# Expert passes of a mixture-of-experts layer, taken one expert or one pair of experts at a time

## The edit

A pass is now a pair of experts: 22 tiles and 66 pieces, four passes. The tiles stay as they are. The selection matrix has 256 columns, 128 for each expert, and one product of the gather has all 256; the gathered rows go through four banks in turn (eight evictions instead of four). The low part of the gathered rows lies where the norm rows are, so the rows of the last norm are loaded after its last use. In the middle of a pair the first expert's output is evicted and scattered, with no gather there. The slots of the weight loads go 0, 1, 2 in turn over the pair, the last tile in slot 1. The cut diff:

```diff
@@ plan
+PAIRED = 2 * MT
+PASSES = EXPERTS // 2
+EXTRA_PASSES = (EXTRA + 1) // 2
-    for j in range(MT):
+    for j in range(PAIRED):
-MOE_SLOT = [j % MSLOTS for j in range(MT)]
+MOE_SLOT = [j % MSLOTS for j in range(PAIRED - 1)] + [1]
@@ memory
-        XGH = me("gathered_hi", [P, KT, P], F32R)
-        XGL = me("gathered_lo", [P, KT, P], F32R)
-        DI = me("dispatch", [P, NT, P], F32R)
+        XGH = me("gathered_hi", [P, KT, 2, P], F32R)
+        XGL = Region(gb_at, gb_at + 8192)("gathered_lo", [P, KT, 2, P], F32R)
+        DI = me("dispatch", [P, NT, 2, P], F32R)
-        RING = ["dve"] * 4 + ["act"] * 2 + ["dve"] * 2 + ["act"] * 2
-        RING_ACT0, RING_DVE0, RING_ACT, RING_DVE = 4, 2, 4, 6
+        RING = ["dve"] * 8 + ["act"] * 4 + ["dve"] * 4 + ["act"] * 2
+        RING_ACT0, RING_DVE0, RING_ACT, RING_DVE = 6, 4, 6, 12
+        def gather_bank(r):
+            return bank[(5, 6, 4, 1)[r % 4]]
@@ PE, gather
-                for r in uses:
-                    if p is NONE_BEFORE and r == 6:
+                for r in range(8, 16):
+                    if p is NONE_BEFORE and r == 12:
                         pe.wait_ge(x2_split, 1)
-                    src = XH if r < 6 else XL
-                    if r >= 6 or p is not NONE_BEFORE:
-                        pe.wait_ge(*ring_count(p, r - 2))
-                    b = ring_bank(r)
-                    for d in range(4):
-                        for t in range(NT):
-                            at = D * t + P * (4 * (r % 2) + d)
-                            last = mm(b[:, P * d:P * d + P], src[:, at:at + P], DI[:, t, :], d == 0 and t == 0, t == NT - 1)
+                    if r >= 12:
+                        pe.wait_ge(*ring_count(p, r - 4))
+                    elif r < 10 and p is not NONE_BEFORE:
+                        pe.wait_ge(*ring_count(p, r - 2))
+                    src = XH if r < 12 else XL
+                    for d in range(2):
+                        for t in range(NT):
+                            at = D * t + P * (2 * (r % 4) + d)
+                            last = mm(gather_bank(r)[:, 2 * P * d:2 * P * d + 2 * P], src[:, at:at + P],
+                                      DI[:, t, :, :].rearrange("p e c -> p (e c)"), d == 0 and t == 0, t == NT - 1)
                     last.then_inc(ring2_ready, 1)
@@ ACT, expert
-                for j in range(MT + 1):
-                    upto = GU_AT[j] + MPIECES if j < MT else PP
+                for j in range(PAIRED + 1):
+                    upto = GU_AT[j] + MPIECES if j < PAIRED else PP
+                    if j == MT + 1:
+
+                        act.wait_ge(piece_used, p * PP + (NF + DOWN_AT[MT - 1] + 1))
+                        act.wait_ge(cur_ready, p * 2 + 2)
+                        out_hi()
                     hi_parts(p, done, max(upto - 1, done))
@@ DVE, expert
-                for j in range(MT + 1):
-                    if j in (2, 3):
-
-                        dve.wait_ge(ring_dve, p * RING_DVE + RING_DVE0)
-                        scattered(p, (0, 1) if j == 2 else (2, 3))
+                for j in range(PAIRED + 1):
+                    if j == MT + 1:
+                        out_lo(p, 1)
+                    if j % MT in (2, 3) and j < PAIRED:
+
+                        first = 4 * (j // MT) + 2 * (j % MT - 2)
+                        dve.wait_ge(ring_dve, p * RING_DVE + (RING_DVE0 + 4 * (j // MT)))
+                        scattered(p, (first, first + 1))
@@ loads, behind the last pass
+            sp.wait_ge(piece_used, n_extra * PP + (NF + PP * (PASSES - 1) + GU_AT[PAIRED - 1] + 2))
+            sp.wait_ge(ring_dve, n_extra * (RING_DVE + 4) + LAST_DVE)
             rows_done(sp, 2)
             rows_of(3)
```

More of the change, by code:

```diff
@@ L302, in program @@
         CBP = me("weight_of_pass", [P, NT, NP])
-        NUI = me("extras_int", [P, 4], I32)
-        CPC = me("combine_of_slot_tok", [P, NT])
-        CWN = me("slot_weight_next", [P, 1])
+        NUI = me("extras_int", [P, 8], I32)
+        CPC = me("combine_of_slot_tok", [P, NT, 2])
+        CWN = me("slot_weight_next", [P, 2])
         CWC = me("slot_weight", [P, 1])
@@ L444, in program @@
         RING_AT, RING_BEFORE = plan_ring(PP)
-        DOWN_AT = {j: pass_pieces.index((j, 2)) for j in range(MT)}
-        GU_AT = {j: pass_pieces.index((j, 0)) for j in range(MT)}
+        DOWN_AT = {j: pass_pieces.index((j, 2)) for j in range(PAIRED)}
+        GU_AT = {j: pass_pieces.index((j, 0)) for j in range(PAIRED)}
         last_use = {}
@@ L705, in _, with pass_loads @@
             sp.dma_start(RTH[:, :, :], router[0].rearrange("(k p) e -> p k e", p=P)).then_inc(router_in, 16)
-            def pass_loads(p, e):
+            def pass_loads(p, first, second):
                 w = exp_gate_up[0].rearrange("e (k p) (g c) -> e p k g c", p=P, g=2)
@@ L714, in pass_loads @@
                     s = MOE_SLOT[m]
+                    e, own = (first, m) if m < MT else (second, m - MT)
                     before = [x for x in range(m) if MOE_SLOT[x] == s]
@@ L718, in pass_loads @@
                     else:
-                        last = max(x for x in range(MT) if MOE_SLOT[x] == s)
+                        last = max(x for x in range(PAIRED) if MOE_SLOT[x] == s)
                         sp.wait_ge(lo_done, NF + PP * (p - 1) + at[last] + split_pieces)
@@ L1398, in _, with gather @@
             mm(bank[0][:, 16:24], ONE[:, :], SEL[:, 1, :], False, True).then_inc(rank_ready, 1)
-            def gather(p, uses):
-                for r in uses:
-                    if p is NONE_BEFORE and r == 6:
+            def gather(p):
+                for r in range(8, 16):
+                    if p is NONE_BEFORE and r == 12:
                         pe.wait_ge(x2_split, 1)
-                    src = XH if r < 6 else XL
-                    if r >= 6 or p is not NONE_BEFORE:
+                    if r >= 12:
+                        pe.wait_ge(*ring_count(p, r - 4))
+                    elif r < 10 and p is not NONE_BEFORE:
@@ L1414, in gather @@
                     last.then_inc(ring2_ready, 1)
             def gather_slots(p):
-                pe.wait_ge(*ring_count(p, 6))
-                for t in range(NT):
-                    last = nc.tensor.transpose(ring_bank(8)[:, P * t:P * t + P], DI[:, t, :].bitcast(F32), ID[:, :])
-                last.then_inc(ring2_ready, 1)
-                pe.wait_ge(*ring_count(p, 7))
-                for t in range(NT):
-                    last = mm(ring_bank(9)[:, 0:1], DI[:, t, :].bitcast(F32), CPC[:, t:t + 1], t == 0, t == NT - 1)
+                pe.wait_ge(*ring_count(p, 12))
@@ new lines, in gather_slots @@
+                for e in range(2):
+                    for t in range(NT):
+                        last = nc.tensor.transpose(ring_bank(16)[:, P * (2 * e + t):P * (2 * e + t) + P],
+                                                   DI[:, t, e, :].bitcast(F32), ID[:, :])
+                last.then_inc(ring2_ready, 1)
+                pe.wait_ge(*ring_count(p, 13))
+                for e in range(2):
+                    for t in range(NT):
+                        last = mm(ring_bank(17)[:, e:e + 1], DI[:, t, e, :].bitcast(F32), CPC[:, t, e:e + 1],
+                                  e == 0 and t == 0, t == NT - 1)
@@ L1425, in gather_slots @@
                 last.then_inc(ring2_ready, 1)
             def scatter(p, uses):
-                pe.wait_ge(out_lo_s, 2 * p + 2)
+                pe.wait_ge(out_lo_s, 4 * p + (2 if uses[0] < 4 else 4))
                 for r in uses:
-                    t, half = r // 2, r % 2
+                    t, half = r % 4 // 2, r % 2
                     if r < 2:
-                        pe.wait_ge(*ring_count(p - 1, 8 + r))
+                        pe.wait_ge(*ring_count(p - 1, 16 + r))
                     else:
@@ L1454, in expert @@
                                 k = 4 * pc + kk
-                                last = product(bank[j % 2][:, :], XGH[:, k, :], XGL[:, k, :], wh[:, kk, :], wl[:, kk, :],
+                                if j == 0 and k % 2 == 0:
+                                    pe.wait_ge(*ring_count(p - 1, 8 + k // 2))
+                                    pe.wait_ge(*ring_count(p - 1, 12 + k // 2))
+                                last = product(bank[j % 2][:, :], XGH[:, k, j // MT, :], XGL[:, k, j // MT, :], wh[:, kk, :], wl[:, kk, :],
                                                k == 0, k == KT - 1)
@@ L1464, in expert @@
                             last.then_inc(et_ready, 1)
[L1465 to L1470, removed]
+                    if j == PAIRED and not final:
+                        pe.wait_ge(disp_ready, p * 5 + 10)
+                        pe.wait_ge(cur_ready, p * 2 + 3)
+                        gather(p)
+                    if j % MT in (1, 2) and j < PAIRED:
+                        first = 4 * (j // MT) + 2 * (j % MT - 1)
+                        scatter(p, (first, first + 1))
                     if j:
```

(140 more changed lines are left out.)

61 lines of the change are left out of this document (29 added, 32 removed).

## The computation

```python
def moe_swiglu(x, w_router, w_gate_up, w_down):
    logits = _f32(x @ w_router)
    top_logits, top_idx = lax.top_k(logits, TOP_K)
    top_w = jax.nn.softmax(top_logits, axis=-1)
    combine = jnp.sum(jax.nn.one_hot(top_idx, N_EXPERTS) * top_w[..., None], axis=-2)
    y = jnp.zeros_like(x)
    for e in range(N_EXPERTS):
        y = y + combine[..., e:e + 1] * swiglu(x, w_gate_up[e], w_down[e])
    return y
```

## The kernel as it stood

| what | before |
|---|---|
| median time, 3 runs | 1413.85 us |
| profiled execution, its own time / its span | 1414.15 / 1412.1 us |
| PE busy / DVE busy / ACT busy, share of the span | 97% / 76% / 61% |
| granted clock, mean | 0.993 |
| weight split on ACT, `exp_w_hi`, each | 1.913 us |
| weight split on DVE, `exp_w_lo`, each | 2.290 us |
| eviction of an expert's output on ACT, `out_hi`, each | 0.688 us |
| the same on DVE, `out_lo`, each | 0.748 us |
| addition of scattered rows on DVE, each | 0.681 us |
| eviction of gathered rows, ACT / DVE, each | 0.598 / 0.691 us |
| dispatch operation on DVE, each | 0.343 us |
| idle time of PE before products of expert parts, 660 us to the tail | 0.9 us |
| memory traffic, 700 to 735 us | 366 GB/s |

### Its profile

The page is one execution under the profiler, slowest core; times in us unless marked ns, Lnnn a source line. Parts: engine busy times, 40 slices in busy tenths (PEclk is TensorE's granted clock), DMA queues, the critical chain, the costliest instruction groups (busy, mean ns, idle before and its releaser), DMA issues.

```text
span 1412.1 us, 22279 instructions
## 1 busy us (share of the span) xinstructions
PE 1369.5 (97%) x8309; PEld 1162.6 (82%) x8309; DVE 1073.7 (76%) x1227; ACT 855.1 (61%) x969; POOL 89.5 (6%) x126
## 2 busy tenths in 40 slices
PE   7999999999999998999999999999999999999995
PEld 7887788899998986778888888888888888888884
DVE  4477766755555743698888898899889888888987
ACT  4654544444443446367777777767777777777772
POOL 1353021000000003000000000000000000000000
PEclk9999999999999999999999999999999999999998
DMA  9530015766643420679899999999999999999991
GB/s 304 161 125 31 2 32 157 230 214 190 187 157 120 150 90 1 225 271 366 295 366 366 321 366 368 319 367 346 339 368 320 366 366 322 366 366 322 367 368 64
DMA packets 293713, 355.20 MB, mean 252 GB/s; under 512 B 7117, under 2 KB 266251, under 8 KB 293643
## 3 DMA queue, kind: packets, MB, share of 16 engines
q1 hardware_dynamic: 293642, 354.25, 75.1%
HBM read 353.17 MB, written 1.05 MB: 251 GB/s over the span
## 4 chain that ended last, share of the span: by engine, by line
PE 55%; DVE 1%; issue 0%; ACT 0%; DVEq 0%
PE banks L758 54%; PE banks L1462 1%; DVE bn L2304 0%; DVE x_tok L2322 0%; DVE x_tok L2557 0%; DVE x_tok L2327 0%; PE banks L1420 0%; DVE out_lo L2480 0%; ACT out_hi L1900 0%; DVE exp_ht_lo L1986 0%; DVE exp_h L2514 0%; ACT exp_ht_hi L1517 0%; DVE mean_var L2311 0%; DVE variance_eps L2313 0%; DVEq L2549 0%
## 5 line engine op out<-in xcount | busy, mean ns | idle before, releaser
L2410 DVE TENSOR_TENSOR exp_w_lo<-raw,exp_w_hi 128x2048 fp32r<-128x2048 f32 x264 | 599.8, 2290 | 64.7 <-ACT exp_w_hi L1517 62.2
L1517 ACT ACTIVATE exp_w_hi<-raw 128x2048 fp32r<-128x2048 f32 x264 | 499.2, 1913 | 18.4 <-PE banks L758 18.4
L758 PE MATMUL banks<-exp_w_hi,gathered_hi 128*128 128x512 f32 x704 | 283.0, 402 | 0.0
L758 PE MATMUL banks<-exp_w_hi,gathered_lo 128*128 128x512 f32 x704 | 275.4, 391 | 0.0
L758 PE MATMUL banks<-exp_w_lo,gathered_hi 128*128 128x512 f32 x704 | 274.2, 389 | 0.0
L1981 DVE TENSOR_TENSOR w_lo<-raw,w_hi 128x1024 fp32r<-128x1024 f32 x132 | 157.5, 1228 | 55.1 <-ACT w_hi L1517 54.6
L758 PEld LDWEIGHTS banks<-exp_w_hi,gathered_lo 128*128 128x128 f32 x704 | 132.1, 188 | 29.1
L758 PE MATMUL banks<-w_hi,operand_hi 128*128 128x256 f32 x528 | 150.3, 285 | 3.3 <-DVE x_tok L2297 1.7
L758 PEld LDWEIGHTS banks<-exp_w_lo,gathered_hi 128*128 128x128 f32 x704 | 132.6, 188 | 25.1
L758 PEld LDWEIGHTS banks<-exp_w_hi,gathered_hi 128*128 128x128 f32 x704 | 132.2, 188 | 24.9
L1517 ACT ACTIVATE w_hi<-raw 128x1024 fp32r<-128x1024 f32 x132 | 133.4, 1054 | 24.8 <-PE banks L758 19.6
(11 more groups left out here) (344 smaller groups left out, 1914.2 us busy)
## 6 DMA issues: line engine op xcount, KB each, us to landing
raw<-in_exp_gate_up SPq DMA_DIRECT2D x176, 1024.0 KB, 9.9
raw<-in_exp_down SPq DMA_DIRECT2D x88, 1024.0 KB, 11.8
raw<-in_ffn_gate_up SPq DMA_DIRECT2D x44, 512.0 KB, 5.3
raw<-in_a_w_in_first SPq DMA_DIRECT2D x11, 1024.0 KB, 5.5
raw<-in_ffn_down SPq DMA_DIRECT2D x22, 512.0 KB, 6.5
raw<-in_w_o SPq DMA_DIRECT2D x8, 1024.0 KB, 5.2
raw<-in_w_kv_shared SPq DMA_DIRECT2D x6, 1024.0 KB, 5.0
raw<-in_mem_kv SPq DMA_DIRECT2D x4, 1024.0 KB, 10.1
```

The costliest lines, as they stand in the source:

```text
L758: return nc.tensor.matmul(out, lhsT, rhs, start=start, stop=stop, skip_group_check=True)
L1517: return nc.scalar.activation(out, in_, ACT.Copy)
L2410: v.tensor_tensor(MWL[:, RING_AT[r], :], RAW[:, at:at + MPIECE], MWH[:, RING_AT[r], :].bitcast(F32), ALU.subtract).then_inc(lo_done, 1)
```

## A guess before measuring

The prediction took PE to set the time in the expert passes. It summed 1413.85 - 14.4 (gathers) + 12 (middles) + 2.2 (start) = 1413.6 and said 1414.0 us, range 1408.0 to 1420.0.

## Timing with the edit

Change in run time: +1.4%.

The changed kernel takes 1433.84 us (median of 4 runs, 1433.2 to 1436.92) against 1414.16 us of the kernel before (4 runs): a ratio of 1.0145, 95% interval 1.0133 to 1.0157, so 20 us slower. The profiled execution has a span of 1431.7 us, against 1412.1 us.

What follows compares the result with a forecast made beforehand.

Steps and rivals of the forecast that it cites:

- the seam between two pairs: Between pairs of experts: a pair's gather is again 32 products, about 3.6 us; slot products double per gather, which evens out.
- PE is the limit, and only its work and its waits count: In the expert passes: PE sets the time, under 1 us idle; only PE work removed and PE waits made count.
- Four dropped gathers save 14.4 us: Between experts: seven gathers become three, saving 4 x 3.61 = 14.4 us of PE work.
- The middle costs 3.0 us four times, 12 us: Middle of a pair: ACT evicts before the next weight split, so PE waits 3.0 us, in four middles 12 us.
- the scatter additions cause no second wait: In tiles after a middle: DVE has about 0.7 us free per tile, enough that scatter additions cost PE no second wait.
- The start costs 2.2 us: At the start: extra DVE dispatch operations, evictions and small operations add about 2.2 us to a chain PE waits for.
- The later load of the last norm rows lands in time: Load of the last norm rows: though issued later, it should land before it is used; no cost given.
- The strongest way to the slower side: Middle's delay outlasts the thin DVE margin of the next two tiles, costing 4.5 us each time, 1420 us; slower had 0.32.

## Looking back

### Why the prediction was wrong

**Main cause.** The kernel became 20 us slower (1433.84 against 1414.16 us) since a net saving of 12.5 us met two new kinds of standstill of PE and the products at half clock, a granted clock of 0.50, behind them (13.6 and 14.2 us by the traces), and a start longer by about 3 us. One is the jump back of PE's loop, whose body had doubled: writing the loop out took the kernel to 1418.17 us. The other is the eviction in the middle of a pair, put ahead of the weight split: moving it behind the split took the kernel to 1419.08 us. With both it took 1402.91 us, against 1413.5 us of the kernel before, measured beside these runs.

**The step that failed: the seam between two pairs.** A seam is where one pass ends and the next begins. The prediction took each of the three remaining seams for one gather of the old kind and some slot products that even out, so for nothing new, and put no price on the jump back of a loop body of doubled length. Most of the error lies there: over the two seams at which the loop jumps back the kernel lost 8.3 and 8.5 us, of which the seam without a jump explains 1.6 us each. The rest, 13.6 us, is 4.4 us of standing still and about 2.4 us of half clock each time. The kernel before with nothing changed but two passes put in one turn of PE's loop lost 13.6 us as well (1427.1 against 1413.5 us). The diff showed the doubled body; the trace of before could not show the price, as its shorter loop jumps back six times without a gap. That the standstill is the fetch of instructions is inferred: one packet of them falls in each of the four gaps, and one in 500 us came with the short loop.

**PE is the limit, and only its work and its waits count.** This held. The intervals of PE's transpositions, one pair per tile, account for 19.3 of the 19.6 us between the two spans. ACT's wait of 1.84 us for a weight load at the first seam reached PE at most as the 0.24 us that PE then waited for ACT.

**Four dropped gathers save 14.4 us.** The sign and the mechanism held. A gather of 32 products of 256 columns took 3.85 us where PE did not wait in it (second seam with the loop written out), against 3.61 us for 128 columns. In the trace the four dropped seams save 4.31 us each, 17.2 us, as the slot products and short gaps go with the gather. But each of the three remaining seams takes 1.6 us more, by the one without a jump: the gather 4.57 instead of 3.61 us, with 0.4 us of it a wait for ACT's eviction of the bank, and twice as many slot products. The net is 12.5 us.

**The middle costs 3.0 us four times, 12 us.** The mechanism was right: in the middle of a pair ACT waits for the down products, evicts, and the split of the weights is late. The bare delay is 2.84 us (a tile of 12.21 instead of 9.37 us). The term was too small, as two of the four waits were followed by products of 0.63 instead of 0.39 us, at half clock, which is 1.2 GHz; that made those tiles 13.80 and 13.50 us. In all it is 14.2 us in the trace, 14.8 us by the experiment. The claim that the scatter additions cause no second wait held: the next tile takes 9.32 us.

**The start costs 2.2 us.** The mechanism, a longer chain of DVE for which PE waits, held. What lies ahead of every changed instruction varies from trace to trace: its last transpositions start between 586.94 and 591.39 us. So the start is counted from them to the third tile's transpositions: 45.3 us in both traces of single experts, 47.2 us in two of the pair form and 48.5 to 48.6 us in the other two, the changed kernel among them. So the chain costs 1.9 us, and in two of four traces products at half clock behind a wait of 1.9 us for DVE add 1.4 us.

**The later load of the last norm rows lands in time.** This held: DVE does not wait for them, and from the last transpositions to the end it is 20.4 us, against 20.2 us before.

The strongest way to the slower side was given as a longer delay in the middle, 1420 us. That was not what happened; without the jumps the kernel took 1418 us, within the range of 1408 to 1420 us. That is partly luck, as the middles cost more and the gathers saved less than forecast, and the trace of that run has an early start.

### What to carry to other kernels

Joining two turns of a loop in one does not only save what lies between them: count what the engine with most instructions has in one turn, and look in the trace for instruction packets while the loop runs. Here a loop with next to none jumped back for nothing, and one that fetched all the time paid 4.4 us a jump and then a stretch at half clock. When a pause of the limiting engine is taken away, go through what the other engines did in it, and place it behind the operations that the limiting engine waits for next: the same two evictions in each of four middles cost 14.2 us ahead of a split and 0.3 us behind it, by the tiles' length.

### What the runs showed of the hardware

- A loop of PE with 464 products and 464 weight loads in a turn ran with one instruction packet in 500 us and no gap at its jumps; with about twice that 21 or 22 packets were fetched and PE stood 4.4 to 4.7 us at each jump (4.42 and 4.43 us with pairs of experts, 4.58 and 4.65 us with single experts, two to a turn). Where between the two lengths the change lies was not tried.
- Straight code fetched at the same rate (18 packets on the same queue with PE's loop written out) and showed no gap: fetching alone left no gap here, the jump did.
- Short waits of PE can cost more than they last. After 1.8 to 1.9 us at the start of the expert passes the granted clock fell to 0.50 in two of four traces of the pair form. After 4.4 us of standing still the granted clock fell to 0.50 each time; after 2.6 us it fell in two of four cases in the changed kernel (tiles of 13.80 and 13.50 against 12.21 us) and in three of four with the loop written out (15.11, 13.81 and 13.59 against 12.13 us). Waits of the same length, 2.62 us, went both ways. The Trainium skill, page "TensorE: Matmul & The Clock Gate", section "What's actually happening", says that the gate passes only half or all of the 2.4 GHz; the stretches at 0.50 and 1.00 agree.
- A product of 256 columns costs hardly more than one of 128: 32 in a gather without a wait took 3.85 us, 0.120 us each, against 3.61 us, 0.113 us each.
